# A fused encoder step: the expert dot products are planned one by one instead of two by two

## The chip, the cores and the metric

The kernel runs on one core of one Trainium2 chip. The metric is the device time of one execution in microseconds.

## What is computed

The reference is one layer of a streaming encoder over 1,024 prompt tokens and 64 sample tokens of width 1,024. Every token goes through a mixing part and an expert part:

```
P = h @ w_in                                     # RWKV-7 columns and differential-attention columns
m = concat(RWKV7_group(P_rw), DiffAttn_group(P_da)) @ w_out
h = LayerNorm_1(alpha*h + m)
# PEER(h), for each token: 8 heads, 16 experts of 16,384 per head
idx, gate = top-16 of the sums of two key scores, softmax
act = gelu(einsum('thed,td->the', u_tab[idx], h))   # 128 dot products of length 1024 per token
f   = einsum('the,thed->td', gate * act, v_tab[idx])
h = LayerNorm_2(alpha*h + f)
```

The RWKV part carries a state along the tokens in chunks of 64. All tensors are float32.

## The kernel before

**Tiles and rounds.** The tokens are cut into five segments: four of 256 prompt tokens (two tiles of 128 each) and one of the 64 sample tokens (one tile). That makes nine tiles, g = 0 to 8. The experts of a tile are worked in the background of the next segment's mixing. In round g the dot products of tile g run ("u"), and beside them the weighted sum of tile g-1 ("v"), so there are ten rounds.

**The u work.** A tile has 128 slots (64 for the last one). For each slot GpSimd gathers 128 rows of the table u, 512 KB, into one of the 8 rows of `ring_u` (line 752), and VectorE multiplies that row with the tile's `h1` and sums it into one column of `dots` (line 1460, a "dot" below). Four slots make a piece (`PIECE = 4`); a tile has 32 pieces. The gather of row n waits until the dot of row n-8 is done (`u_used`, line 760); the dot waits for the landing (line 1459).

**The v work.** GpSimd gathers 128 rows of the table v for one token into one of the 11 rows of `ring_v`, and TensorE multiplies it with the token's weights into `pacc` (line 1110), half of the columns in each of two parts. A v piece is four tokens. The gather waits until the row was summed 11 rows before (`v_summed`, line 770).

**The mixing.** It is a list of steps ("mix"), each a named cut (`cuts`, line 199) in one of two generators, "main" and "attn": embed, then for each of four pairs of heads rwkv, levels, chunks and attention, then project, norm, query and topk. Segment 0 mixes alone; u work begins when its first tile has its experts. The layer's weights stream through `wts` from SyncE's queue.

**The order.** `plan()` (line 272) writes one list for all engines, and each engine walks it (`interleave`, line 553) and emits its own share of each entry, so every engine executes in the order of the list. `spread(g, mixes)` (line 224) fills a round: each mix carries a share of the u work and of the v work (`BUDGET`, `cuts`), the shares are summed up, and after each mix as many u parts and v parts are put as are due:

```
due_u = bool(left_u) and n_u - len(left_u) < round(sum_u * n_u)
```

A turn of that loop puts one v part if due, then one u part if due, until neither is. `n_u` is the number of u parts of the round, 64 before: a u part is two dots. `alternate(g)` (line 248) makes the last two rounds, in which no mixing is left, from slices of both lists. ScalarE and TensorE emit nothing for a u part. GpSimd issues all four gathers of a u piece at the place of its part 0 (line 791), and those of a v piece at its first part (line 793); the store of the finished tile follows v piece 4.

VectorE has work of its own in only some of the mixes: for example none in four of the five "level" steps, none in "p1", "u" and "state", but much in "shifted", "decay", "grams", "max", "probs" and in each "query" from the third on (`best`, line 1440).

Of the kernel before, what the change touches and what calls it, by code (L numbers as in the profile page):

```python
# [28 lines left out]
ALU = mybir.AluOpType  # L29
# [25 lines left out]
PIECE = 4  # L55
U_ROWS = 8
# [27 lines left out]
TILES = [(s, t) for s in SEGMENTS for t in range(s.tiles)]  # L84
# [71 lines left out]
def u_slots(g):  # L156
    return SLOTS // folds(g)


def u_pieces(g):  # L160
    return u_slots(g) // PIECE


def u_before(g):
    return sum(u_pieces(x) for x in range(g))


def v_pieces(g):
    return TILES[g][0].rows // PIECE
# [53 lines left out]

def spread(g, mixes):

    left_u = [(q, part) for q in range(u_pieces(g)) for part in range(2)] if g < len(TILES) else []
    left_v = [(q, c) for q in range(v_pieces(g - 1)) for c in range(2)] if g > 0 else []
    n_u, n_v = len(left_u), len(left_v)
    order = [("open", g, None)]
    all_u, all_v = sum(x[1] for x in mixes), sum(x[2] for x in mixes)  # L230
    sum_u = sum_v = 0.0
    for name, free_u, free_v in mixes:
        order.append(("mix", None, name))
        sum_u, sum_v = sum_u + free_u / all_u, sum_v + free_v / all_v
        while True:
            due_u = bool(left_u) and n_u - len(left_u) < round(sum_u * n_u)
            due_v = bool(left_v) and n_v - len(left_v) < round(sum_v * n_v)
            if due_v:
                order.append(("v", g - 1, left_v.pop(0)))
            if due_u:  # L240
                order.append(("u", g, left_u.pop(0)))
            if not due_u and not due_v:
                break
    assert not left_u and not left_v
    return order + [("close", g, None)]


def alternate(g):

    us = [("u", g, (q, part)) for q in range(u_pieces(g)) for part in range(2)] if g < len(TILES) else []  # L250
    vs = [("v", g - 1, (q, c)) for q in range(v_pieces(g - 1)) for c in range(2)]
    out, n = [], BESIDE if us else 0
    for i in range(n):
        out += vs[2 * i:2 * i + 2] + us[i * len(us) // n:(i + 1) * len(us) // n]
    return [("open", g, None)] + out + vs[2 * n:] + [("close", g, None)]
# [16 lines left out]
def plan():  # L272

    order = [("mix", None, x[0]) for x in merged(SEGMENTS[0])]
    for s in SEGMENTS[:-1]:
        mixes = closed(s, 1) + merged(SEGMENTS[s.n + 1])
        rounds = range(s.first_tile, s.first_tile + s.tiles)
        share, at, half = [x[1] / sum(y[1] for y in mixes) + x[2] / sum(y[2] for y in mixes) for x in mixes], 0, 0.0  # L280
        for g in rounds:
            end = at
            while end < len(mixes) and (g == rounds[-1] or half < 2.0 * (FIRST_ROUND if g == 0 else (g - rounds[0] + 1) / s.tiles)):
                half += share[end]
                end += 1
            order += spread(g, mixes[at:end])
            at = end
    for g in range(SEGMENTS[-1].first_tile, len(TILES) + 1):
        order += alternate(g)
    return order  # L290
# [31 lines left out]
def build(nc, ins, outs):  # L322
# [3 lines left out]
    with ctx:  # L326
        def sb(name, shape, dt=F32):
            return ctx.enter_context(nc.sbuf_tensor(name, shape, dt))

        def sem(name):  # L330
            return ctx.enter_context(nc.semaphore(name))
# [54 lines left out]
        ring_u = sb("ring_u", [P, U_ROWS, D])  # L386
        ring_v = sb("ring_v", [P, V_ROWS, D])
        h1 = sb("h1", [P, 4, D])
        dots = sb("dots", [P, SLOTS])
# [67 lines left out]
        p1s, us, s_out = (rkk[:, i * HD:(i + 1) * HD] for i in range(3))  # L457
# [64 lines left out]
        S = {n: sem(n) for n in names}  # L522
        s_u = [sem(f"u_row{r}") for r in range(U_ROWS)]
# [19 lines left out]
        def landed(n):  # L543

            return 16 * (n // U_ROWS + 1)
# [850 lines left out]
        def _(v):  # L1396
# [56 lines left out]

            def u_part(g, q, part):

                for k in range(part * PIECE // 2, (part + 1) * PIECE // 2):
                    n, slot = (u_before(g) + q) * PIECE + k, q * PIECE + k
                    row = n % U_ROWS
                    v.wait_ge(s_u[row], landed(n))
                    v.tensor_tensor_reduce(ring_u[:, row, :], ring_u[:, row, :], h1[:, g % 4, :], 1.0, 0.0, ALU.mult, ALU.add,  # L1460
                                               dots[:, slot:slot + 1]).then_inc(S["u_used"], 1)

            def v_part(g, q, c):
                pass
# [23 lines left out]
            def mixing(steps):  # L1488
                for kind, s, j in steps:
# [169 lines left out]
                    elif kind == "topk":  # L1659
# [45 lines left out]
                        if t == s.tiles - 1:  # L1705
                            leave(v, "dve")
                        yield "second"
            interleave({c: mixing(STEPS[c]) for c in STEPS}, u_part, v_part, extra)


# [87 lines left out]
```

## Time and profile before

| what | value |
|---|---|
| time, median of 3 runs | 4249.88 us (4231.53 to 4251.41) |
| profiled execution | 4261.5 us |
| its span, first to last instruction | 4259.7 us |
| busy: TensorE / VectorE / GpSimd / ScalarE | 68% / 57% / 56% / 16% |
| bytes moved by DMA | 1325.36 MB, mean 311 GB/s |
| gathers (u and v) / dots | 2176 / 1088 |

A busy share is an average over the span. In the rows, PE is TensorE, DVE is VectorE, ACT is ScalarE, POOL is GpSimd, SP is SyncE, and L1460 is line 1460. "Issue" in a chain is time in which the engine waited for nothing that the profile shows, and "another core or an unknown queue" is a releaser that it doesn't name; this program has one core.

### The profile page before, as it was taken

The numbers are of one execution on the slowest core, as the hardware profiler recorded it, in microseconds if no ns is written. First come the engines' busy times: TensorE is split into PE (matmuls) and PEld (weight loads), VectorE is DVE, ScalarE is ACT, GpSimd is POOL, SyncE is SP. The second block draws the span as 40 slices with busy tenths as digits, with TensorE's granted clock in tenths as the row PEclk, the third lists the DMA queues.
The fourth block names the chain that finished last, engine by engine and source line by source line (L and its number), as shares of the span: only waits on it lengthen the run. The fifth ranks groups of instructions, "written<-read, shape, count | busy, mean of one in ns | idle before, by whom it ended". The sixth has DMA issues, their size and how long they took to land.

```text
span 4259.7 us, 48966 instructions
## 1 busy us (share of the span) xinstructions
PE 2884.5 (68%) x18591; PEld 1597.3 (37%) x18591; DVE 2419.3 (57%) x5633; ACT 672.1 (16%) x1913; POOL 2391.0 (56%) x2194
## 2 busy tenths in 40 slices
PE   7886476777837676768557777658646665576566
PEld 5666354445414343445024443345113232231011
DVE  3327877664874455667845655558745455583411
ACT  3321122220012122101012222101011111000000
POOL 0001356665455665665665665565767667667664
PEclk9888677887978787879887887779866667778888
DMA  3125688888878888899998897888999989999997
GB/s 109 68 80 212 219 311 305 297 339 318 319 298 329 326 304 315 318 366 357 344 357 307 332 339 279 307 344 318 364 373 368 364 324 377 389 373 378 369 358 295
DMA packets 371523, 1325.36 MB, mean 311 GB/s; under 512 B 40188, under 2 KB 75416, under 8 KB 360152
## 3 DMA queue, kind: packets, MB, share of 16 engines
q0 software_dynamic: 314576, 1145.45, 71.7%
q1 hardware_dynamic: 56712, 176.79, 11.1%
q8 instruction: 147, 2.41, 0.2%
q14 instruction: 88, 0.72, 0.0%
HBM read 1310.53 MB, written 11.29 MB: 310 GB/s over the span
## 4 chain that ended last, share of the span: by engine, by line
PE 18%; issue 15%; POOL 10%; another core or an unknown queue 10%; DVE 8%; DMA 8%; ACT 2%; SPq 0%; DVEq 0%; ACTq 0%
PE pacc L1110 6%; POOL ring_v L752 6%; DMA ring_v<-in_peer_v,idx_t 5%; POOL ring_u L752 5%; PE pm L1071 4%; PE pm L1085 3%; DVE ring_u L1460 2%; DMA ring_u<-in_peer_u,idx 2%; PE pm L1302 1%; PE pm L1090 1%; DVE arena L1717 1%; DVE arena L1714 1%; DVE arena L1715 1%; PE pm L1316 1%
## 5 line engine op out<-in xcount | busy, mean ns | idle before, releaser
L752 POOL DMA_INDIRECT ring_u<-in_peer_u,idx x1088 | 1227.9, 1129 | 1112.1 <-DVE dots L1460 408.1
L1460 DVE CUSTOM_DVE_ANT_0 ring_u<-ring_u,h 128x1024 f32<-128x1024 f32 x1088 | 1293.2, 1224 | 557.9 <-DMA ring_u<-in_peer_u,idx 407.4
L752 POOL DMA_INDIRECT ring_v<-in_peer_v,idx_t x1042 | 1112.4, 1068 | 718.6 <-PE pacc L1110 390.1
L1110 PE MATMUL pacc<-ring_v,spread_w 128*32 128x512 f32 x4168 | 1023.0, 741 | 476.6 <-DMA ring_v<-in_peer_v,idx_t 321.4
L1085 PE MATMUL pm<-arena 64*64 64x64 f32 (+1 forms) x6256 | 381.0, 260 | 288.6 <-issue 165.0
L1071 PE MATMUL pm<-hT,wts 128*128 128x256 f32 (+2 forms) x2656 | 549.2, 368 | 20.4 <-DMA wts<-in_sets 8.0
L1110 PEld LDWEIGHTS pacc<-ring_v,spread_w 128*32 128x32 f32 x4168 | 166.5, 121 | 1045.5 <-DMA ring_v<-in_peer_v,idx_t 648.4
L1071 PEld LDWEIGHTS pm<-hT,wts 128*128 128x128 f32 x2656 | 470.4, 212 | 137.5 <-issue 70.2
L1085 PEld LDWEIGHTS pm<-arena 64*64 64x64 f32 x6256 | 300.9, 159 | 455.6 <-issue 277.1
L1071 PE MATMUL pm<-wts,hT 128*128 128x384 f32 (+1 forms) x576 | 202.7, 507 | 6.6 <-DMA wts<-in_sets 6.6
L1071 PE MATMUL pm<-wts,mixT 128*128 128x128 f32 (+1 forms) x1152 | 160.6, 288 | 33.6 <-issue 22.2
L1071 PEld LDWEIGHTS pm<-wts,mixT 128*128 128x128 f32 (+1 forms) x1152 | 146.0, 196 | 58.9 <-issue 57.3
L1071 PEld LDWEIGHTS pm<-wts,hT 128*128 128x128 f32 (+1 forms) x576 | 109.2, 192 | 98.5 <-issue 39.8
L1090 PE MATMUL pm<-arena,block_in 128*128 128x256 f32 (+1 forms) x360 | 114.1, 437 | 35.6 <-ACT arena L932 20.0
L1476 DVE SCALAR_TENSOR_TENSOR h<-h,pacc 128x1024 f32<-128x1024 f32 (+1 forms) x9 | 11.0, 1220 | 214.2 <-PE pacc L1110 120.2
L1613 DVE MEMSET pm<- 64x64 f32 (+1 forms) x48 | 6.2, 130 | 207.6 <-PE pm L1302 161.5
L1713 DVE MAX8 arena<-arena 128x8 f32<-128x128 f32 (+3 forms) x216 | 62.1, 288 | 72.7 <-ACT arena L1035 66.6
L1614 DVE TENSOR_REDUCE arena<-pm 128x1 f32<-128x640 f32 (+8 forms) x56 | 52.0, 928 | 67.8 <-PE pm L1302 36.7
L1460 DVE DVE_READ_ACCUMULATOR2_ANT dots<- 128x1 f32 x1088 | 89.4, 82 | 0.0
L1316 PE MATMUL pm<-arena 128*128 128x128 f32 (+2 forms) x328 | 66.7, 370 | 31.9 <-ACT arena L992 22.9
L1302 PE MATMUL pm<-arena 64*128 64x512 f32 (+4 forms) x224 | 87.7, 570 | 0.0
L1090 PEld LDWEIGHTS pm<-arena,block_in 128*128 128x128 f32 x360 | 66.2, 218 | 51.2 <-ACT arena L932 22.4
(223 smaller groups left out, 2659.0 us busy)
## 6 DMA issues: line engine op xcount, KB each, us to landing
wts<-in_sets SPq DMA_DIRECT2D x82, 1536.0 KB
ring_u<-in_peer_u,idx POOLq DMA_INDIRECT x1088
ring_v<-in_peer_v,idx_t POOLq DMA_INDIRECT x1042
wts<-in_sets SPq DMA_DIRECT2D x11, 1024.0 KB
arena<-in_subkeys SPq DMA_DIRECT2D x5, 1024.0 KB
arena<-in_x_prompt SPq DMA_DIRECT2D x8, 512.0 KB
out<-arena SPq DMA_DIRECT2D x64, 64.0 KB
out<-h POOLq DMA_DIRECT2D x8, 512.0 KB
```

The costliest lines, as they stand in the source:

```text
L752: pool.indirect_dma_start(out=out, out_offset=None, in_=table, in_offset=bass.IndirectOffsetOnAxis(ap=index.bitcast(U32), axis=0)).then_in ...
L1071: x = pe.matmul(out, lhs(k), rhs(k), start=(k == 0), stop=(k == KT - 1 and not more))
L1085: x = pe.matmul(pm[h, bank, col:col + width], lhs[h], rhs[h], start=start, stop=stop, skip_group_check=True)
L1090: pe.matmul(pm[:, bank, 0:w], ident[:, :], old.rearrange("p c n -> p (c n)")[:, 0:w], start=True, stop=False, skip_group_check=True)
L1110: x = pe.matmul(pacc[out, c, :], spread_w[:, blocks % 2, quad, place % EIGHTH, :], row[:, c * 512:(c + 1) * 512], start=(place == 0), stop ...
L1302: x = pe.matmul(pm[0:r, bank, 0:m], qT[hc, sl(s, t)], keysT[hc, n:n + m], start=True, stop=True)
L1316: x = pe.matmul(pm[0:r, 4, 0:P], attT[0:m, b, 0:r], vals[0:m, b, :], start=(b == 0), stop=(b == nb - 1))
L1460: v.tensor_tensor_reduce(ring_u[:, row, :], ring_u[:, row, :], h1[:, g % 4, :], 1.0, 0.0, ALU.mult, ALU.add, dots[:, slot:slot + 1]).then_ ...
L1614: tl.told(v.tensor_reduce(negm[0:r, of], sc, AX.X, ALU.max, negate=True), S["max_ready"])
L1713: tl.link(v.max(values[:, 0:8], x))
L1714: tl.link(v.max_index(places[:, 0:8], values[:, 0:8], x))
L1715: tl.link(v.match_replace(work, values[:, 0:8], x, LOW))
```

## The change

A u part is one dot instead of two. `spread` and `alternate` make `PIECE` = 4 parts per piece instead of 2, so a round has `n_u` = 128 u parts, and the function of VectorE that emits a part emits a single dot. Nothing else is touched.

```diff
--- before.py
+++ after.py
@@ -223,7 +223,7 @@
 
 def spread(g, mixes):
 
-    left_u = [(q, part) for q in range(u_pieces(g)) for part in range(2)] if g < len(TILES) else []
+    left_u = [(q, part) for q in range(u_pieces(g)) for part in range(PIECE)] if g < len(TILES) else []
     left_v = [(q, c) for q in range(v_pieces(g - 1)) for c in range(2)] if g > 0 else []
     n_u, n_v = len(left_u), len(left_v)
     order = [("open", g, None)]
@@ -247,7 +247,7 @@
 
 def alternate(g):
 
-    us = [("u", g, (q, part)) for q in range(u_pieces(g)) for part in range(2)] if g < len(TILES) else []
+    us = [("u", g, (q, part)) for q in range(u_pieces(g)) for part in range(PIECE)] if g < len(TILES) else []
     vs = [("v", g - 1, (q, c)) for q in range(v_pieces(g - 1)) for c in range(2)]
     out, n = [], BESIDE if us else 0
     for i in range(n):
@@ -1453,12 +1453,11 @@
 
             def u_part(g, q, part):
 
-                for k in range(part * PIECE // 2, (part + 1) * PIECE // 2):
-                    n, slot = (u_before(g) + q) * PIECE + k, q * PIECE + k
-                    row = n % U_ROWS
-                    v.wait_ge(s_u[row], landed(n))
-                    v.tensor_tensor_reduce(ring_u[:, row, :], ring_u[:, row, :], h1[:, g % 4, :], 1.0, 0.0, ALU.mult, ALU.add,
-                                               dots[:, slot:slot + 1]).then_inc(S["u_used"], 1)
+                n, slot = (u_before(g) + q) * PIECE + part, q * PIECE + part
+                row = n % U_ROWS
+                v.wait_ge(s_u[row], landed(n))
+                v.tensor_tensor_reduce(ring_u[:, row, :], ring_u[:, row, :], h1[:, g % 4, :], 1.0, 0.0, ALU.mult, ALU.add,
+                                       dots[:, slot:slot + 1]).then_inc(S["u_used"], 1)
 
             def v_part(g, q, c):
                 pass
```

## Rows read from the trace of the kernel before

**Rows 1.** The page: span and busy time of each engine.

```profile
span 4259.7 us, 48966 instructions
...
PE 2884.5 (68%) x18591; PEld 1597.3 (37%) x18591; DVE 2419.3 (57%) x5633; ACT 672.1 (16%) x1913; POOL 2391.0 (56%) x2194
```

**Rows 2.** Four stretches: busy time, TensorE clock, DMA share and GB/s.

```profile
core 0: us, PE busy (x) PEld busy (x) DVE busy (x) ACT busy (x) POOL busy (x), PEclk, DMA share, GB/s
...
399.00:1224.00 825.00, 546.87 (x3895) 364.97 (x3895) 598.61 (x1487) 148.32 (x411) 465.61 (x399) 0.80 0.83 303
1224.00:3054.00 1830.00, 1277.07 (x8431) 705.86 (x8432) 1121.52 (x2541) 301.57 (x813) 1115.97 (x1014) 0.81 0.88 327
3054.00:3847.00 793.00, 481.98 (x2437) 215.37 (x2430) 434.10 (x968) 89.71 (x299) 541.06 (x501) 0.70 0.96 368
3847.00:4078.00 231.00, 133.41 (x388) 22.45 (x387) 85.68 (x139) 6.99 (x17) 163.56 (x162) 0.83 0.97 367
```

**Rows 3.** The page's groups: the gathers and the dot products.

```profile
L752 POOL DMA_INDIRECT ring_u<-in_peer_u,idx x1088 | 1227.9, 1129 | 1112.1 <-DVE dots L1460 408.1
L1460 DVE CUSTOM_DVE_ANT_0 ring_u<-ring_u,h 128x1024 f32<-128x1024 f32 x1088 | 1293.2, 1224 | 557.9 <-DMA ring_u<-in_peer_u,idx 407.4
L752 POOL DMA_INDIRECT ring_v<-in_peer_v,idx_t x1042 | 1112.4, 1068 | 718.6 <-PE pacc L1110 390.1
```

**Rows 4.** Chain that ended last, shares by line, 1224 to 3847 us.

```profile
by line: issue 23.0%; another core or an unknown queue 12.0%; PE pacc L1110 7.7%; DMA ring_v<-in_peer_v,idx_t 7.1%; PE pm L1071 6.9%; POOL ring_v L752 6.7%; POOL ring_u L752 5.5%; PE pm L1085 4.7%; DVE ring_u L1460 3.8%; DMA ring_u<-in_peer
```

**Rows 5.** The same chain in one query stage, 1936 to 2070 us.

```profile
by line: DVE ring_u L1460 18.6%; DVE arena L1717 12.5%; DVE arena L1714 12.3%; DVE arena L1715 12.0%; DVE arena L1716 10.5%; DVE arena L1713 9.3%; PE pm L1071 8.1%; issue 6.1%; DVE arena L1448 2.7%; DVE arena L1450 2.4%; PE pm L1079 2.0%; P
```

**Rows 6.** Two query stages, columns as in rows 2.

```profile
1936.00:2070.00 134.00, 108.89 (x525) 64.59 (x524) 110.71 (x443) 13.54 (x37) 70.99 (x69) 0.91 0.89 333
2869.00:3002.00 133.00, 108.28 (x527) 64.71 (x525) 110.35 (x443) 13.92 (x38) 71.71 (x68) 0.92 0.85 313
```

**Rows 7.** One pair of heads in segments 0, 1, 3 and 4, same columns.

```profile
103.00:170.00 67.00, 60.34 (x593) 45.16 (x592) 24.35 (x54) 24.77 (x76) 0.00 (x0) 0.85 0.16 54
750.00:856.00 106.00, 76.89 (x713) 47.87 (x712) 64.88 (x121) 26.56 (x74) 65.25 (x56) 0.90 0.82 300
...
2339.00:2475.00 136.00, 105.38 (x780) 57.61 (x780) 75.91 (x139) 29.82 (x80) 87.31 (x76) 0.82 0.88 326
3247.00:3366.00 119.00, 79.33 (x396) 34.85 (x388) 60.52 (x127) 17.21 (x58) 83.85 (x76) 0.66 0.97 374
```

**Rows 8.** Timeline of VectorE: start us, us, instruction, [idle before].

```profile
1537.59 0.96 DVE L1614 TENSOR_REDUCE arena<-pm 128x1 f32<-128x768 f32 x1
1538.58 1.22 DVE L1460 CUSTOM_DVE_ANT_0 ring_u<-ring_u,h 128x1024 f32<-128x1024 f32 x1
...
1539.73 1.22 DVE L1460 CUSTOM_DVE_ANT_0 ring_u<-ring_u,h 128x1024 f32<-128x1024 f32 x1
...
1540.88 0.16 DVE L1618 RECIPROCAL arena<-arena 128x2 f32<-128x2 f32 x1
```

**Rows 9.** Timeline of POOL at a gather held for a dot.

```profile
1977.29 0.94 POOL L752 DMA_INDIRECT ring_u<-in_peer_u,idx  x1 [0.30 <-issue]
1983.67 1.68 POOL L752 DMA_INDIRECT ring_u<-in_peer_u,idx  x1 [5.44 <-DVE dots L1460]
1985.65 0.94 POOL L752 DMA_INDIRECT ring_u<-in_peer_u,idx  x1 [0.30 <-issue]
1986.90 0.94 POOL L752 DMA_INDIRECT ring_v<-in_peer_v,idx_t  x1 [0.31 <-issue]
```

**Rows 10.** Waits, 1224 to 3054 us: total, times, longest.

```profile
PEld pacc L1110 <- DMA ring_v<-in_peer_v,idx_t: 273.3, 143, 14.3
POOL ring_v L752 <- PE pacc L1110: 226.4, 49, 19.6
POOL ring_u L752 <- DVE dots L1460: 204.3, 48, 9.8
```

**Rows 11.** Gathers into ring_u: ns min/median/max.

```profile
L752 POOL DMA_INDIRECT ring_u<-in_peer_u,idx x1088: 933/938/2012, 399.5 to 4071.0; - x182
```

## Prediction

> **What bounds the kernel now.** No engine is full: TensorE is busy 68% of the span of 4259.7 us, VectorE 57%, GpSimd 56% [rows 1]. So I read the run by stretches [rows 2]. The background work begins near 399 us. From there to 3847 us mixing and background share the engines, and the DMA engines are busy 0.83, then 0.88, then 0.96; from 3847 to 4078 us only the background of the last tiles is left, at 0.97. The reader should see two regimes: up to 3054 us there is slack on every resource, so the order of the work decides; behind it the transfers nearly do.
>
> The chain that ended last says what the order costs [rows 4]. Between 1224 and 3847 us (2,623 us) the largest named shares are TensorE's v matmuls (7.7%), the landing of v rows (7.1%), GpSimd's issue of v and u gathers (6.7% and 5.5%), and only 3.8%, or 100 us, is VectorE's dots. The query stages are another thing: in one of 134 us the chain runs through VectorE, 18.6% or 24.9 us of it in dots [rows 5], and VectorE is busy 110.71 us of the 134, in the other of these stages 110.35 of 133 [rows 6].
>
> How much the background stretches the mixing is read from a pair of heads: 67 us alone in segment 0, 106 us with background in segment 1, 136 and 119 us in segments 3 and 4 [rows 7].
>
> **What the change moves.** No instruction is added or removed: 1,088 dots at 1.19 us (1293.2 / 1088) and the same gathers [rows 3]. TensorE's, ScalarE's and SyncE's streams stay as they are, since the v parts keep their places among the mixes. Two streams are reordered.
>
> First, VectorE's. Part i of n is due when round(sum_u x n) passes i, so at sum_u x n = i + 0.5. In pieces, the pairs of piece q are due at q + 0.25 and q + 0.75; the single dots at q + 0.125, 0.375, 0.625 and 0.875. Dots 0 and 2 move an eighth of a piece earlier, dots 1 and 3 as much later. Rounds 2 to 5 take 1,830 us [rows 2], a piece 1830 / 4 / 32 = 14.3 us, an eighth 1.8 us. Working the rule through the 728 gaps behind the mixes of rounds 0 to 7: before, 310 are empty, 360 hold two dots and 58 four or more; after, 103 are empty, 425 hold one, 123 two and 77 more. 369 of these 1,024 dots change their gap, 366 by a single mix. Many mixes are empty on VectorE; joined over those, 402 stretches lie between VectorE's own steps. Of these, 179 keep their dots, 57 empty ones get one or two, and 85 go from two to one or none.
>
> Second, GpSimd's. Where u and v are due in one mix, the loop alternates one v part with one dot instead of two, and part 0 is due earlier. Of 272 u pieces, 28 go one v piece earlier, one goes two earlier and one goes one later.
>
> **Term 1, the dots on the chain: a gain.** The timeline shows the place [rows 8]: the maximum ends, two dots run back to back from 1538.58 to 1540.88 us, and only then VectorE takes the next step, with no idle time before it: its input was ready. One dot there would let it go 1.15 us earlier, unless the dot moved away meets another such place. In the query stages nothing is won: VectorE sets their pace, and its sum is the same within a dot or two. Two of them hold 49.8 of the 100 us [rows 5, 6]. Of the remaining 50 us the gain is nil at one end (every moved dot lands where it costs as much) and half, 25 us, at the other. I take a quarter, 12 us: 57 stretches that had slack get a dot, against 85 relieved, so about two thirds of the relief is paid elsewhere.
>
> Ahead of 1224 us no usable chain is shown. By the same rate, 50 us in 2,356 us outside the query stages, the 695 us there (825 less a query stage of 130) hold 15 us. But VectorE is busier, 598.61 of 825 us, and a pair costs 39 us more than alone, so at most four times 39 = 156 us stand behind the dots [rows 2, 7]. Gain: nil to a quarter of 156, 39 us; I take a quarter of 15, 4 us, by the stretch that the chain does show. Together -16 us, from 0 to -64.
>
> **Term 2, GpSimd held by the fourth dot: a loss.** GpSimd issues a piece's four gathers in a row, each after the dot that frees its row. Before, the wait is at most for two pairs: one gather stands 5.44 us for a dot, the next follows, then v [rows 9]. With T the start of the second pair, v follows at T + 1.2 + 2 x 1.24 = T + 3.7 us (1.24 us from gather to gather in these rows). With single dots the fourth starts 1.8 us behind T, ends at T + 3.0 and v follows at T + 4.2 us: 0.5 us later. There are 48 such waits (204.3 us) from 1224 to 3054 us [rows 10] and 408.1 us in the whole run [rows 3], so some 96. If each delay reached TensorE, +48 us; if none, 0. V landings and v issues are 13.8% of the chain [rows 4], so I take +7 us.
>
> **Term 3, v behind u.** In 30 places a v piece is issued behind four u gathers, 5 us later, and the u piece earlier. At most 30 x 5 x 13.8% = +21 us by the share of v in the chain, and -8 us by that of u issues, 5.5% [rows 4]. I take nil: the next piece stands where it stood, and the ring of 11 rows bridges one piece.
>
> **Term 4, the port between the two engines.** Gathers into `ring_u` take 938 ns at the median and at most 2012 ns [rows 11], their mean is 1129 ns [rows 3]; the excess is 1088 x 0.191 = 208 us. The maximum is less than one gather and one dot (0.94 + 1.22), so no gather stood for both dots of a pair. As many dots as before can hold as many gathers: nil. At the bad end the holds double, 208 us of GpSimd's time, of which 12.2% (its share of the chain, 6.7 + 5.5) is 25 us. The Trainium skill (SBUF — State Buffer, section Who interferes with whom) says that a VectorE instruction with two SBUF inputs shuts out a GpSimd instruction that reads SBUF until it ends, and that whoever issues first wins. By that rule each single dot may catch a gather of its own, which speaks against this change, and the sum would be +16 instead of -9.
>
> The last 413 us hold no mixing [rows 2]: nil.
>
> **Sum.** -16 + 7 = -9 us on the profiled execution of 4261.5 us gives 4252.5; it stands 11.6 us over the median of the runs, so against the median: 4249.9 - 9 = 4241 us. A measurement of this kernel tells some 0.5%, 21 us, from no change.
>
> **Rivals.**
> *VectorE is tighter than the chain shows.* For it: 73% busy in segment 1, and the 39 us per pair. Against it: 3.8% in the chain later on. Then term 1 is 25 us, its half, and 27 of the 39 us; with term 2 at 7: -45, 4205 us.
> *GpSimd is held and v rows are late next* (slower). The place is a v gather behind the fourth gather of a u piece. For it: TensorE waited 273.3 us in 143 waits for v rows from 1224 to 3054 us, and GpSimd 226.4 us in 49 waits for TensorE [rows 10], so the two run close. Against it: most held v rows have slack. With term 2 at its end of 48 and half of term 1: +40, 4290 us. It decides once a third of the holds reach TensorE (16 of 48 us).
> *The transfers set the pace.* For it: 0.96 and 368 GB/s from 3054 to 3847 us; against it: 0.83 to 0.88 in the 2,655 us before [rows 2]. Then 4250 us. The Trainium skill (DMA: Bandwidth & Descriptors, Specifications) gives some 358 GB/s as HBM's limit for a core; the 368 GB/s of that row lies over it, so the trace does not bear it out as a hard stop.
> *More gathers are held at the port*: +25 on the sum, 4266 us.
> That the change does nothing is excluded by the order: 369 dots move.
>
> **Chances.** Forecast 0.36 (of it 0.05 faster and 0.01 slower by over 0.5%), tighter VectorE 0.28, GpSimd held 0.22, transfers 0.09, port 0.05. So faster 0.33, within 0.5% 0.44, slower 0.23. The forecast's own range is 4215 to 4255. The whole range, 4200 to 4290, takes in the centres of both outer cases and leaves some 0.2 beyond them.
>
> **What would show it.** Right: dots in the chain fall below 3.8% outside the query stages while the query stages keep their 133 to 134 us; pairs of heads get a few us shorter; GpSimd's waits for dots become more and shorter, at about 400 us in total. Term 2 is wrong if TensorE's waits for v rows fall. The slower rival shows as more of those waits, in pairs of heads. Wrong altogether: the gain or loss sits behind 3847 us, or in the query stages.

## The result, and the profile after

The changed kernel is slower. It took 4289.92 us at the median of 24 runs (4249.09 to 4318.78) against 4252.42 us for the kernel before in 24 runs beside it (4209.26 to 4309.77), a ratio of 1.0101 [1.0076, 1.0127], or some +43 us (the two medians lie 37.5 us apart). The forecast of 4241 us had the wrong sign. The time is that of the slower rival (4290 us), at the top edge of the whole range.

Runs of one kernel scatter by about 1% on either side, and the kernel before had medians from 4195 to 4243 us in the five groups of experiments, which ran on four chips. So every ratio below is against the kernel before in the same group, and times of different groups are not set against each other. A ratio leaves out runs over 1.5% above the kernel's fastest; where one very low run made that cut bite, the median of all runs is given as well.

The page after, its first lines and the groups that answer to [rows 1, 3]:

```profile
span 4288.6 us, 48979 instructions
...
PE 2903.5 (68%) x18591; PEld 1603.7 (37%) x18591; DVE 2424.1 (57%) x5633; ACT 671.3 (16%) x1913; POOL 2390.2 (56%) x2194
...
L752 POOL DMA_INDIRECT ring_u<-in_peer_u,idx x1088 | 1213.3, 1115 | 1179.7 <-DVE dots L1459 477.4
L1459 DVE CUSTOM_DVE_ANT_0 ring_u<-ring_u,h 128x1024 f32<-128x1024 f32 x1088 | 1299.9, 1225 | 536.3 <-DMA ring_u<-in_peer_u,idx 453.7
L752 POOL DMA_INDIRECT ring_v<-in_peer_v,idx_t x1042 | 1126.3, 1081 | 680.8 <-PE pacc L1110 347.0
```

A dot, a gather and the number of both are as before (1225 ns against 1224, 1115 against 1129). What grew is idle time: GpSimd waited 477.4 us for dots instead of 408.1, VectorE 453.7 us for landings instead of 407.4. The profiled execution took 4290.47 us, the span is 28.9 us longer than before, and the windows say where. Columns as in [rows 2]; the first four lines answer to them. Of the other five, the lines from 1953 and 2893 us are the query stages of [rows 6], those from 750, 2369 and 3278 us the pairs of heads of [rows 7]:

```profile
core 0: us, PE busy (x) PEld busy (x) DVE busy (x) ACT busy (x) POOL busy (x), PEclk, DMA share, GB/s
...
397.00:1236.00 839.00, 561.42 (x3895) 365.29 (x3895) 598.99 (x1487) 146.99 (x411) 460.70 (x399) 0.79 0.81 295
1236.00:3079.00 1843.00, 1287.75 (x8405) 709.59 (x8405) 1124.33 (x2543) 302.16 (x813) 1121.21 (x1010) 0.81 0.87 325
3079.00:3881.00 802.00, 473.74 (x2455) 216.18 (x2455) 436.96 (x970) 89.67 (x299) 542.72 (x505) 0.71 0.96 368
3881.00:4100.00 219.00, 133.66 (x373) 22.13 (x374) 79.88 (x130) 7.00 (x17) 153.71 (x155) 0.76 0.97 367
...
750.00:858.00 108.00, 82.89 (x705) 46.37 (x704) 65.18 (x122) 25.70 (x73) 67.82 (x58) 0.91 0.86 318
1953.00:2088.00 135.00, 110.89 (x515) 66.50 (x516) 112.32 (x443) 13.54 (x37) 74.74 (x69) 0.88 0.88 329
2369.00:2513.00 144.00, 108.49 (x793) 59.56 (x792) 76.42 (x139) 30.24 (x80) 87.94 (x76) 0.79 0.87 320
3278.00:3400.00 122.00, 67.79 (x367) 30.02 (x366) 59.78 (x124) 17.20 (x58) 79.49 (x76) 0.65 0.94 356
2893.00:3026.00 133.00, 109.79 (x517) 65.08 (x517) 112.60 (x444) 14.18 (x39) 74.15 (x70) 0.92 0.87 322
```

The three stretches of mixing grew by 14, 13 and 9 us (825, 1830 and 793 before); the stretch behind them, which has no mixing, gave 12 us back (231 before), and the last stretch to the end of the span took 7 of these (189 us against 182). The two query stages take 135 and 133 us (134 and 133 before), the pairs of heads 108, 144 and 122 us (106, 136 and 119). So the loss lies in the mixing and outside these query stages.

The chain that ended last, shares by line, first from 1236 to 3881 us (2,645 us), then in the query stage from 1953 to 2088 us:

```profile
by line: issue 19.1%; another core or an unknown queue 10.7%; PE pacc L1110 10.3%; PE pm L1071 8.7%; PE pm L1085 5.3%; POOL ring_v L752 5.2%; DMA ring_v<-in_peer_v,idx_t 5.1%; DVE ring_u L1459 4.5%; POOL ring_u L752 4.3%; DMA ring_u<-in_pee
...
by line: DVE ring_u L1459 17.8%; DVE arena L1713 12.2%; DVE arena L1714 11.9%; DVE arena L1716 11.8%; issue 10.6%; DVE arena L1715 9.9%; PE pm L1071 9.5%; DVE arena L1712 9.0%; DVE arena L1448 2.7%; PE pm L1079 2.4%; DVE arena L1450 2.4%; A
```

Dots hold 4.5%, or 119 us, of the chain against 3.8% and 100 us [rows 4]. Two query stages hold 2 x 24.0 = 48 us of it, as before [rows 5]; outside them the dots went from 50 to 71 us, not down. TensorE's matmuls on v rows went from 7.7% (202 us) to 10.3% (272 us).

The timeline of POOL shows what became of the hold in [rows 9]:

```profile
2012.49 1.67 POOL L752 DMA_INDIRECT ring_u<-in_peer_u,idx  x1 [1.18 <-issue]
2014.47 0.94 POOL L752 DMA_INDIRECT ring_u<-in_peer_u,idx  x1 [0.30 <-issue]
2020.72 0.94 POOL L752 DMA_INDIRECT ring_u<-in_peer_u,idx  x1 [5.32 <-DVE dots L1459]
2027.82 1.68 POOL L752 DMA_INDIRECT ring_u<-in_peer_u,idx  x1 [6.16 <-DVE dots L1459]
2029.80 0.94 POOL L752 DMA_INDIRECT ring_v<-in_peer_v,idx_t  x1 [0.30 <-issue]
```

Before, the fourth gather of the piece followed the third and v came 1.25 us behind it. Here the dots stand singly, some 7 us apart, the fourth gather waits 6.16 us of its own, and the v row behind both goes out 9.1 us after the third gather, not 3.2 us after it as in [rows 9]. A tally over the trace from 500 to 3850 us finds no fourth gather waiting over 1 us before, and 35 after (184 us). The timeline stands in a query stage, where the hold is plain but cost no time (135 us against 134); 27 of the 35, some 140 us of the 184, lie outside the query stages, the longest 16.9 us.

The waits from 500 to 3850 us, total, times, longest, in the kernel before:

```profile
PEld pacc L1110 <- DMA ring_v<-in_peer_v,idx_t: 466.3, 259, 16.3
POOL ring_v L752 <- PE pacc L1110: 361.6, 83, 19.6
POOL ring_u L752 <- DVE dots L1460: 357.5, 81, 11.1
...
PE pacc L1110 <- DMA ring_v<-in_peer_v,idx_t: 232.1, 129, 15.4
```

and after:

```profile
PEld pacc L1110 <- DMA ring_v<-in_peer_v,idx_t: 482.9, 255, 18.2
POOL ring_u L752 <- DVE dots L1459: 416.8, 93, 16.9
...
POOL ring_v L752 <- PE pacc L1110: 328.7, 68, 19.9
PE pacc L1110 <- DMA ring_v<-in_peer_v,idx_t: 247.4, 132, 18.0
```

GpSimd waits 59 us longer for dots. TensorE's waits for v rows grew by 16 us only, and in a second profile of the changed kernel they stand at 471.1 and 234.0 us, level with before. So this view does not show the slower rival's last step, from the held gather to TensorE.

The granted clock of TensorE is another thing that could have changed. The 26 recorded runs of the changed kernel have 0.7945 in the mean. In the group of experiment 6 it is 0.7935 for the changed kernel and 0.7940 for the one before. Over all kernels, a run whose clock is 0.001 above its kernel's mean is some 2.6 us shorter (a line laid through 358 runs; one run at 0.721 is left out), so half a thousandth is worth 1 us of the 40. The clock is not the cause of the loss.

### The profile page after: what moved, and what is told of

It is laid out like the page before. It is cut to its first block, busy times and chain, and to the rows that moved or that the text cites. A ratio compares the mean times of both kernels' runs of the same rounds, so it can differ in the third digit from the quotient of the medians.

```text
span 4288.6 us, 48979 instructions
## 1 busy us (share of the span) xinstructions
PE 2903.5 (68%) x18591; PEld 1603.7 (37%) x18591; DVE 2424.1 (57%) x5633; ACT 671.3 (16%) x1913; POOL 2390.2 (56%) x2194
## 4 chain that ended last, share of the span: by engine, by line
PE 22%; issue 13%; DVE 10%; another core or an unknown queue 9%; POOL 9%; DMA 6%; ACT 1%; ACTq 0%; DVEq 0%; SPq 0%
PE pacc L1110 8%; PE pm L1071 5%; POOL ring_v L752 5%; POOL ring_u L752 4%; DMA ring_v<-in_peer_v,idx_t 4%; PE pm L1085 3%; DVE ring_u L1459 3%; DMA ring_u<-in_peer_u,idx 2%; PE pm L1302 1%; PE pm L1090 1%; PE pm L1316 1%; DVE arena L1713 1%; DVE arena L1714 1%; DVE arena L1716 1%
## 5 line engine op out<-in xcount | busy, mean ns | idle before, releaser
L752 POOL DMA_INDIRECT ring_u<-in_peer_u,idx x1088 | 1213.3, 1115 | 1179.7 <-DVE dots L1459 477.4
L1459 DVE CUSTOM_DVE_ANT_0 ring_u<-ring_u,h 128x1024 f32<-128x1024 f32 x1088 | 1299.9, 1225 | 536.3 <-DMA ring_u<-in_peer_u,idx 453.7
L752 POOL DMA_INDIRECT ring_v<-in_peer_v,idx_t x1042 | 1126.3, 1081 | 680.8 <-PE pacc L1110 347.0
L1110 PE MATMUL pacc<-ring_v,spread_w 128*32 128x512 f32 x4168 | 1040.6, 735 | 468.8 <-DMA ring_v<-in_peer_v,idx_t 329.7
L1085 PEld LDWEIGHTS pm<-arena 64*64 64x64 f32 x6256 | 292.2, 155 | 453.0 <-issue 279.8
L1071 PE MATMUL pm<-wts,mixT 128*128 128x128 f32 (+1 forms) x1152 | 172.8, 299 | 53.7 <-issue 44.2
L1071 PEld LDWEIGHTS pm<-wts,mixT 128*128 128x128 f32 (+1 forms) x1152 | 155.4, 204 | 82.6 <-issue 81.0
```

The costliest lines, as they stand in the source:

```text
L752: pool.indirect_dma_start(out=out, out_offset=None, in_=table, in_offset=bass.IndirectOffsetOnAxis(ap=index.bitcast(U32), axis=0)).then_in ...
L1071: x = pe.matmul(out, lhs(k), rhs(k), start=(k == 0), stop=(k == KT - 1 and not more))
L1085: x = pe.matmul(pm[h, bank, col:col + width], lhs[h], rhs[h], start=start, stop=stop, skip_group_check=True)
L1110: x = pe.matmul(pacc[out, c, :], spread_w[:, blocks % 2, quad, place % EIGHTH, :], row[:, c * 512:(c + 1) * 512], start=(place == 0), stop ...
```

## The experiments

Every kernel computes all of the reference; only places in the list change. In words, the theories: the **late fourth dot** holds GpSimd's block of four gathers and v behind it (A in the expectations); **v behind u** in GpSimd's own new order (B); **single dots** cost by being single, in places that the chain passes (C); later **dots against gathers** (D in the expectations: what matters is where a dot stands against the gathers of its piece), **place among the mixes** (E: any shift of the dots costs, the place before was a good one), and **block issue** (F: the four gathers issued at one place turn small shifts into holds). The places below are in pieces: pairs at 0.25 and 0.75 before, single dots at 0.125, 0.375, 0.625 and 0.875 after. Each ratio rests on 12 runs of the kernel, unless another number stands there.

**1. Which engine's order costs?** Two kernels split the change: the planner makes both lists, and one engine walks the other list.

```diff
-    order = plan()
+    order, paired = plan(), plan(2)
...
-            for kind, g, arg in order:
+            for kind, g, arg in paired:
```

The loop is GpSimd's walk, so that is VectorE's change alone. The second kernel is its mirror, pairs on VectorE and GpSimd on the new list.

> VectorE executes its dots singly, as in the changed kernel; GpSimd issues its gathers in the order of the kernel before. Theory A (GpSimd is held by a piece's fourth dot, which now stands later in VectorE's list, and the v gathers behind it come late): the hold is VectorE's doing, so nearly all of the loss stays, ratio to before 1.007 to 1.012. Theory B (30 v pieces stand behind four u gathers): the loss goes, 1.000 within 0.003. Theory C (single dots stand in places of VectorE's list that the chain passes): the loss stays as in A, 1.007 to 1.012; other runs tell A from C.

> The converse: VectorE executes its dots in pairs, in the order of the kernel before; GpSimd issues its gathers in the changed order, with 28 u pieces one v piece earlier. Theory A and C: no loss, ratio to before 1.000 within 0.003. Theory B: the whole loss, 1.007 to 1.012, with more waiting of TensorE for v rows.

Measured: VectorE's order alone 1.0076 [1.0038, 1.0115] (4274.43 against 4240.51 us), GpSimd's alone 1.0058 [1.0025, 1.009] (4263.66). The first is what A and C wanted; the second lies between the answers, as A and C wanted no loss there and B the whole of it. Both streams cost, some 32 and 25 us by these ratios, and the two sum to about the whole (57 against 43 us, the intervals are wide enough). With VectorE's part alone, 33 fourth gathers wait; with GpSimd's alone, one.

**2. Is it the block of four gathers?** On the changed kernel each u gather moves to the place of its own dot.

```diff
-                elif kind == "u" and arg[1] == 0:
-                    u_piece(g, arg[0])
+                elif kind == "u":
+                    u_row(g, *arg)
```

> The changed kernel, but GpSimd issues one u gather at the place of each single dot, in place of all four of a piece at the place of its first. Theory A: v gathers no longer stand behind a piece's fourth dot, so the loss goes and may turn into a gain, ratio to before 0.99 to 1.003. Theory B: the grouping of u ahead of v is gone as well, 0.995 to 1.003. Theory C: VectorE's list is that of the changed kernel, so the loss stays, 1.007 to 1.012, or more, since the first gather of a piece is then no earlier than its dot's place allows and rows land later.

Measured: 0.9983 [0.9949, 1.0018] (4232.94 us). The single dots are all there and the loss is gone.

**3. Is it the fourth dot?** On the changed kernel the fourth dot moves to the place of the third.

```diff
+                for k in ((0,), (1,), (2, 3), ())[part]:
```

> The changed kernel, but the third and the fourth dot of a piece stand together at the third's place; the first two stay single. Theory A: the fourth dot frees its row a quarter of a piece (3.6 us) earlier than in the changed kernel, so the v gathers behind are let go as early as before the change or earlier: ratio to before 0.995 to 1.003. Theory B: GpSimd's order is the changed one, the loss stays, 1.007 to 1.012. Theory C: half of the single placements are left, so about half of the loss, 1.003 to 1.007.

Measured: 1.0033 [0.9998, 1.0068] (4254.09 us), between the answers of A and B and where C wanted it; GpSimd still has its new order here. Against the changed kernel (1.0101) only the fourth dot moved, and some 0.7% went. So the next group keeps GpSimd's old order and moves only dots.

> The mirror image: GpSimd in the order of the kernel before; first and second dot single (0.125, 0.375), third and fourth together (0.625). Theory A: the fourth dot comes an eighth of a piece earlier than in the kernel before, no loss or a small gain, 0.994 to 1.002. Theory C: half of the loss, 1.002 to 1.005.

> GpSimd in the order of the kernel before; on VectorE the first and second dot of a piece stand together (at 0.125 of the piece), the third and the fourth single (0.625, 0.875). Theory A: the fourth dot stands as late as with four singles, so the loss of that run (1.0076) stays, 1.004 to 1.010. Theory C: half of the single placements, half of the loss, 1.002 to 1.005.

The first has dots at 0.125, 0.375 and a pair at 0.625: 1.0003 [0.9972, 1.0034] (4237.5 against 4243.09 us). The second has a pair at 0.125 and single dots at 0.625 and 0.875, `((0, 1), (), (2,), (3,))`: its median is 4280.53 us, 0.9% above, but with one run at 4207.56 the ratio came out as 0.9998 [0.9952, 1.0044], which decides nothing. It was run again.

> A repeat of the run with the first two dots together and the last two single, since its runs lay wide (median of all 4280.5 us against 4243 us of before, but one run at 4207.6 us). Theory A: 1.004 to 1.010, with some 30 waits of GpSimd at the fourth gather of a piece, where the kernel before has none. Theory C: 1.002 to 1.005.

Measured: 1.0056 [1.0026, 1.0086] (4225.82 against 4195.4 us). Two single dots with the fourth one early cost nothing; two with the fourth one late cost half a per cent. So the singling by itself doesn't cost. But the second dot moved as well (0.375 in the one, 0.125 in the other), so this pair does not show that the fourth dot is what costs. The pair that does is 1.0003 here and 1.0076 under 1: the same three dots and the same order of GpSimd, the fourth dot at 0.625 and at 0.875. The two stand in different groups, but their intervals do not touch.

**4. A late fourth dot with no single dot at all**, `((0, 1), (), (), (2, 3))`, **and pairs that are only earlier**, `((0, 1), (), (2, 3), ())`, both with GpSimd's old order:

> GpSimd in the order of the kernel before; no dot is single: the first and second stand together at 0.125 of the piece, the third and fourth together at 0.875 (before: 0.25 and 0.75). Theory A: the fourth dot stands as late as in the changed kernel, and the third waits with it, so the v gathers behind are let go later still: 1.007 to 1.015. Theory C (single dots are the fault): no single dot is left, 0.998 to 1.003.

> The same with the second pair early: the first and second dot at 0.125, the third and fourth at 0.625. Theory A: GpSimd is let go earlier than in the kernel before: 0.992 to 1.001. Theory C: 0.998 to 1.003. A loss of over 0.004 would speak against both, for any deviation from the even pairs being bad.

Measured: late 1.0113 [1.0073, 1.0154] (4246.89 us, 9 runs), as forecast by the late fourth dot. But early 1.0079 [1.005, 1.0108] (4229.77 us, 10 runs), where that theory wanted no loss: two fourth gathers wait there. It differs from the kernel at 1.0003 in one thing, the second dot at 0.125 and not at 0.375. All three kernels of this group with that early second dot lose: 1.0079 with the last two at 0.625, 1.0056 with the fourth at 0.875, 1.0113 with both there. Among them a later fourth dot alone costs nothing more. So the late fourth dot costs where the second one stands at 0.375, as in the change; the loss of an early second dot is another, whose cause is open. The clock may have a part in it: TensorE's granted clock is 0.7931 in the mean with early pairs and 0.8002 in the kernel before beside it, worth some 18 of the 33 us at 2.6 us for each 0.001, if it is a cause and not a result.

**5. GpSimd's new order with the last two gathers held back** to the place of the third part, pairs on VectorE (the second kernel of 1 with the edit shown under 6):

> VectorE in pairs as before; GpSimd in the changed order, but the last two gathers of a piece are issued at the place of its third part instead of with the first two. The run with all four at the first place gave 1.0058. Theory A carried over to GpSimd's order (a u piece that stands ahead of v is held for its last dots, and v with it): the loss goes, 0.996 to 1.002. Theory B (v is late by the time of issue of the u gathers ahead of it): two of the four are still ahead, about half stays, 1.002 to 1.004.

Measured: 1.0031 [1.0002, 1.0061] (4216.04 us), against 1.0058 with the block, where A wanted 0.996 to 1.002 and B 1.002 to 1.004. The intervals overlap; it tells little.

**6. Two gathers at a time, on either kernel.** The kernel before with two gathers at each pair's place, and the changed one with two at the places of dots 0 and 2:

```diff
-                for k in range(PIECE):
+                for k in range(half * PIECE // 2, (half + 1) * PIECE // 2):
...
-                elif kind == "u" and arg[1] == 0:
-                    u_piece(g, arg[0])
+                elif kind == "u" and arg[1] % 2 == 0:
+                    u_half(g, arg[0], arg[1] // 2)
```

> The kernel before, dots in pairs, but GpSimd issues two u gathers at the place of each pair, in place of all four of a piece at the place of its first pair. It is the control of the run with single gathers (0.9983). Theory A (the loss comes from v gathers that stand behind u gathers held for a dot): the kernel before has the same fault in a smaller measure, so it gains as well, ratio 0.992 to 0.999, and GpSimd waits less for dots than the 408 us of before. Theory C (single dots in places that the chain passes): pairs without the hold are then better than singles without it, 0.985 to 0.993. If the finer issue is worth nothing here, 0.997 to 1.003, then single gathers only took away what single dots had cost.

> The changed kernel with single dots, but GpSimd issues the first two gathers of a piece at the place of its first dot and the last two at the place of its third. Theory A and D: the fourth dot no longer holds the v gathers that stand between the two places; most of the loss goes, 0.997 to 1.004. Theory E: VectorE's list is the changed one, so the loss stays, 1.006 to 1.012.

> The changed kernel itself on the chip of this call, as a yardstick for the other three. All theories: 1.007 to 1.013.

> A repeat of single dots with gathers two by two (0.9964, interval 0.9933 to 0.9995), the one kernel that came out under the one before. If that was real, 0.993 to 0.999; if it was chance among many runs, 0.998 to 1.004. Either way far from the 1.0101 of the changed kernel.

Measured: the kernel before gains nothing, 1.0009 [0.9978, 1.004] (4247.76 against 4243.09 us). That is a miss of the late fourth dot's theory, which wanted 0.992 to 0.999: GpSimd's waits for dots fell from 357.5 to 212.8 us there, and the time did not. The changed kernel goes to 0.9964 [0.9933, 0.9995] (4224.55 against 4238.43 us), while the change itself, in the same group, stands at 1.0108 [1.0055, 1.0161] (4285.94 us, 6 runs). In another group the two-by-two version was at 0.9914 [0.9881, 0.9947], 0.9930 by the medians of all runs (4176.66 against 4205.91 us). It beats the kernel before twice, and the change by 61 us (4285.94 - 4224.55).

The timeline of POOL in a query stage of the two-by-two version of the changed kernel:

```profile
2001.51 0.94 POOL L752 DMA_INDIRECT ring_u<-in_peer_u,idx  x1 [0.30 <-issue]
2002.75 0.94 POOL L752 DMA_INDIRECT ring_v<-in_peer_v,idx_t  x1 [0.30 <-issue]
...
2006.48 1.84 POOL L752 DMA_INDIRECT ring_v<-in_peer_v,idx_t  x1 [0.30 <-issue]
2008.63 0.94 POOL L752 DMA_INDIRECT ring_u<-in_peer_u,idx  x1 [0.30 <-issue]
2014.88 1.68 POOL L752 DMA_INDIRECT ring_u<-in_peer_u,idx  x1 [5.31 <-DVE dots L1459]
2016.87 0.94 POOL L752 DMA_INDIRECT ring_u<-in_peer_u,idx  x1 [0.31 <-issue]
2023.12 0.94 POOL L752 DMA_INDIRECT ring_u<-in_peer_u,idx  x1 [5.32 <-DVE dots L1459]
2024.37 0.94 POOL L752 DMA_INDIRECT ring_v<-in_peer_v,idx_t  x1 [0.30 <-issue]
```

and its waits from 500 to 3850 us:

```profile
PEld pacc L1110 <- DMA ring_v<-in_peer_v,idx_t: 401.9, 242, 22.0
POOL ring_v L752 <- PE pacc L1110: 367.1, 92, 26.6
...
POOL ring_u L752 <- DVE dots L1459: 297.5, 82, 9.6
PE pacc L1110 <- DMA ring_v<-in_peer_v,idx_t: 183.6, 140, 21.8
```

The holds did not vanish: two gathers still stand 5.3 us each for a dot. But a v piece now goes out between the two halves of a u piece (2002.75 to 2006.48), ahead of the holds and not behind them. Over the mixing GpSimd waits 119 us less for dots than in the changed kernel (297.5 against 416.8), and TensorE 64 us less for v rows (183.6 against 247.4). Its repeat shows 291.7 and 191.6 us. These sums alone do not explain the gain, though. The kernel before with its gathers two by two has 202.5 us for v rows and no gain, and under 8 a kernel with 187.2 us is slower.

**7. Shift everything by an eighth of a piece.** Pairs and block of gathers together, an eighth of a piece early (dots `((0, 1), (), (2, 3), ())`, gathers at part 0) or late (`((), (0, 1), (), (2, 3))`, gathers at part 1). These ask for theories D and E. Dots and gathers keep their distance; only the place among the mixes moves, and v's place against them.

> Dots in pairs at 0.125 and 0.625 of a piece, and GpSimd issues the piece's gathers at 0.125 too: the whole u work of the kernel before, moved an eighth of a piece earlier on both engines. Theory D (what counts is how a dot stands to the gathers in GpSimd's list: a late fourth dot holds the queue, an early dot waits for its landing): nothing moves between the two, so no loss, 0.997 to 1.003, where the same pairs against the old order of gathers gave 1.0079. Theory E (any displacement of the u work among the mixes costs, since the mixes have a few bad places): 1.003 to 1.010.

> The same moved an eighth later: pairs at 0.375 and 0.875, all gathers of a piece at 0.375. Theory D: 0.997 to 1.003. Theory E: 1.003 to 1.010. If one of the two shifts costs and the other gives, it is the share of u work in certain mixes that counts, 0.99 to 1.01 with opposite signs.

Measured: 1.013 [1.0081, 1.018] (4286.05 against 4238.43 us, 1.0112 by the medians of all runs) and 1.0115 [1.0076, 1.0154] (4289.8 us), 6 runs each. Both cost as much as the change, with no single dot and two and one fourth gathers waiting. That refutes dots against gathers, and speaks for the place among the mixes. The early one isn't a shift alone: it is GpSimd's new order (1.0058) with the early pairs (1.0079), and the two losses make 1.37% together, about what it shows. The early one's waits:

```profile
PEld pacc L1110 <- DMA ring_v<-in_peer_v,idx_t: 447.6, 242, 21.9
POOL ring_v L752 <- PE pacc L1110: 396.0, 87, 24.1
...
POOL ring_u L752 <- DVE dots L1460: 314.9, 68, 13.3
...
PE pacc L1110 <- DMA ring_v<-in_peer_v,idx_t: 228.5, 127, 21.6
```

They are below those of the kernel before throughout, but for GpSimd's wait for TensorE (396.0 against 361.6), and the kernel is 1.3% slower. A total of waits does not rank these kernels.

**8. The same shifts, gathers two by two** at each pair's place (theory F against E):

> Pairs at 0.125 and 0.625 of a piece as in the run that gave 1.013, but each pair's two gathers are issued at its own place. Theory F (issuing four gathers at once is what makes the time depend on the place of the u work): the loss goes, 0.996 to 1.004, and TensorE waits some 200 us for v rows from 500 to 3850 us in place of 228. Theory E (the places of the dots among VectorE's own steps cost): VectorE's list is the same as in that run, so 1.008 to 1.016.

> The mirror: pairs at 0.375 and 0.875 (1.0115 with the four gathers at once), each pair's gathers at its own place. Theory F: 0.996 to 1.004. Theory E: 1.007 to 1.015.

Measured: early 1.0011 [0.9972, 1.0051] (by the medians of all runs 4224.86 against 4205.91 us, 1.0045), late 1.0077 [1.0041, 1.0114] (4237.97 us). Splitting the block takes most of the early shift's loss away, but not the late one's. So neither place nor block is the whole. The late one's waits:

```profile
POOL ring_v L752 <- PE pacc L1110: 490.0, 93, 28.0
...
POOL ring_u L752 <- DVE dots L1460: 203.6, 50, 10.0
PE pacc L1110 <- DMA ring_v<-in_peer_v,idx_t: 187.2, 115, 12.2
```

GpSimd waits less for dots and TensorE less for v rows than in the kernel before (357.5 and 232.1 us), and it is 0.8% slower; only GpSimd's wait for TensorE is longer (490.0 against 361.6).

The early one has the same GpSimd stream as the repeat of single dots two by two, in the same group; VectorE's list alone differs. Pairs at 0.125 and 0.625 take 4224.86 us there, single dots 4176.66 us: once the block is split, the single dots are worth 48 us against these pairs (41 us by the ratios, 1.0011 and 0.9914). The granted clock is higher with them, 0.804 against 0.795 in the mean, and whether that brings part of the gain or comes with it isn't shown.

| dots at | gathers | ratio |
|---|---|---|
| .25 .25 .75 .75 (before) | four at .25 | 1 |
| same | two by two | 1.0009 [0.9978, 1.004] |
| same | four at .125 | 1.0058 [1.0025, 1.009] |
| same | two at .125, two at .625 | 1.0031 [1.0002, 1.0061] |
| .125 .375 .625 .875 (the change) | four at .125 | 1.0101 [1.0076, 1.0127] |
| same | two by two | 0.9964 [0.9933, 0.9995]; 0.9914 [0.9881, 0.9947] |
| same | one by one | 0.9983 [0.9949, 1.0018] |
| same | four, old place | 1.0076 [1.0038, 1.0115] |
| .125 .375 .625 .625 | four at .125 | 1.0033 [0.9998, 1.0068] |
| same | four, old place | 1.0003 [0.9972, 1.0034] |
| .125 .125 .625 .875 | four, old place | 1.0056 [1.0026, 1.0086] |
| .125 .125 .875 .875 | four, old place | 1.0113 [1.0073, 1.0154] |
| .125 .125 .625 .625 | four, old place | 1.0079 [1.005, 1.0108] |
| same | four at .125 | 1.013 [1.0081, 1.018] |
| same | two by two | 1.0011 [0.9972, 1.0051]; 1.0045 by medians |
| .375 .375 .875 .875 | four at .375 | 1.0115 [1.0076, 1.0154] |
| same | two by two | 1.0077 [1.0041, 1.0114] |

## Why the prediction was wrong

**The step that failed** is the sizing of terms 2 and 3, with term 1's gain behind it. Term 2 had +7 us and the runs show some +30; term 3 had nil and GpSimd's order alone cost some 25 us; term 1 had -16 us and no gain was seen with the gathers four at a time. The intervals behind these figures reach 11 to 16 us to either side, so they are sizes and need not add up.

*Term 2, GpSimd held by the fourth dot (+7, end +48).* The mechanism is in the trace, and the experiments bear it out for the dots of the change: with the fourth dot beside the third VectorE's order costs nothing (1.0003), with it late 0.76%; in GpSimd's new order it is 0.33% against 1.01%. Either pair puts the late fourth dot at some 30 us, where the term had 7. Its place in VectorE's list alone is not the reason, since the same list with a split block loses nothing (0.9964). The prediction put the fourth dot 1.8 us behind the old place of its pair, a mean over whole rounds, and so let v go 0.5 us later. In the query stages single dots stand some 7 us apart, and there the fourth gather waits 6.16 us more; the 35 held fourth gathers stand 5.3 us in the mean. (GpSimd's waits for dots as a whole grew by 69 us, against the 48 us at the term's end.) Then it took 13.8% of the sum, because that is the share of v in the chain. That share says how much of the time v was last; it says nothing of what an added delay does where v is just short of last. (That this is how the delay reaches the time is an explanation, not shown.) VectorE's order alone, terms 1 and 2 together, cost 0.76%, some 32 us, where -9 was forecast.

*Term 3, v behind u (nil, end +21).* GpSimd's new order alone cost 0.58%, some 25 us. The prediction's reason for nil, that the ring of 11 rows bridges one piece, doesn't hold: 30 moved pieces are enough. Whether the later v or the earlier u gathers cost is not separated.

*Term 1, the dots on the chain (-16).* The chain shows the opposite outside the query stages, 71 us of dots instead of 50. It isn't nil in itself: with the block split, single dots are 48 us under pairs at 0.125 and 0.625, in one group and with one GpSimd stream. Against pairs at their old places the gain would be 15 us or more (0.9964 and 0.9914 against 1.0009), but these are of different groups and GpSimd's order differs, so a gain of term 1's size is argued here, not shown. With the gathers four at a time none was seen: 1.0003 for the single dots without the late fourth.

*Term 4 and the last 413 us* were right: gathers took 1115 ns against 1129, an excess of 1088 x 0.177 = 193 us against 208, and the last stretches without mixing lost nothing (408 us against 413). The Trainium skill's rule on the port (SBUF — State Buffer, Who interferes with whom) stood beside an alternative sum of +16. By the gathers' own rows no more of them were held: 288 took over 1 us, against 308 before.

*The rivals.* The tighter VectorE is out. "GpSimd held, v late next" was right in its place (pairs of heads, not the query stages or behind 3847 us) and in its direction. That its size came out, 4290 us, is partly luck: it put +40 on VectorE's order alone and nothing on GpSimd's, where the runs show some 32 and 25 us. Its last link, to TensorE, is not shown: TensorE's waits for v rows rose little with the loss (16 us) and not at all in the repeat. They fell by 64 us with the cure, but a split block lowers them also where it gains nothing (202.5 us at 1.0009) and where the kernel is slower (187.2 us at 1.0077). Where the loss sits on TensorE's side is therefore not settled.

*The signs to look for.* Query stages as before: right. Pairs of heads shorter: wrong, 2 to 8 us longer. GpSimd's waits for dots more: 103 against 88 in the whole run, right; shorter, about 400 us in total: wrong, 477.4 us. It was the loudest sign of the loss.

**What stays open.** Pairs shifted by an eighth of a piece in either direction cost as much as the whole change, though no wait grows to match, and early pairs alone cost 0.79% with two held fourth gathers. With the block split the early shift costs 0.1 to 0.5% and the late one still 0.8%. So the kernel before seems to stand in a favourable place among its mixes, and which step makes it so is not known. The granted clock is 0.001 to 0.007 lower in the five kernels with shifted pairs (all early or all late) than in the one before beside them, and 0.003 and 0.006 higher in the two-by-two version of the change; at 2.6 us for each 0.001 that is 3 to 18 us of their losses, and 9 and 15 us of its gain. Whether a better order brings the clock or the clock the time isn't shown. A larger `ring_u` was not tried.

## What to carry to other kernels

When one engine's work is cut finer, cut the queue that feeds it as well, and measure both: an in-order queue shared by two streams is held by the last element of a block, and everything of the other stream waits behind that one. Here the same finer cut cost 1.0% with blocks of four and gained 0.4 to 0.9% with blocks of two. Small delays in many places should not be priced by the share that their stream has of the critical chain; in this plan a shift of the pairs by an eighth of a piece, with gathers four at a time, moved the time by 0.8 to 1.3%, and no view of the trace told it ahead; only a measurement does, with a dozen runs or more for either kernel.

## What was not expected of the hardware

One kernel's time on one core scatters from 4202 to 4303 us within a group (29 runs of the kernel before), and its median went from 4195.4 to 4243.09 us between groups. The chip seems to be part of that: the two groups on one chip have 4195.4 and 4205.91 us, the three on three others 4238.43 to 4243.09. The scatter within a group goes with TensorE's granted clock as well: the run of 4202 us had 0.799, that of 4303 us 0.721, the other 27 0.786 to 0.801. The effects of this study are of that size, so a single profile can point the wrong way: the two-by-two version's profiled execution took 4243.68 us and the kernel before's, in front of the prediction, 4261.5 us, and neither is its median.
